# Two full-height logits passes instead of three half-height ones in the attention stage of a hybrid decoder step

**Trace summary.** The page is one execution under the profiler, slowest core; times in us unless marked ns, Lnnn a source line. Parts: engine busy times, 40 slices in busy tenths (PEclk is TensorE's granted clock), DMA queues, the critical chain, the costliest instruction groups (busy, mean ns, idle before and its releaser), DMA issues.

```text
span 2909.2 us, 43506 instructions
## 1 busy us (share of the span) xinstructions
PE 2833.9 (97%) x18231; PEld 2744.3 (94%) x18231; DVE 1350.6 (46%) x1825; ACT 824.3 (28%) x1312; POOL 118.2 (4%) x82
## 2 busy tenths in 40 slices
PE   7999999999999999999999999989999999999998
PEld 7999999999999999888889888879999999999998
DVE  7766344343243344454455544553543442442444
ACT  6665221111111112243333333342221121111121
POOL 1000100000000001200000000001000000000000
PEclk9999999999999999999999999989999999999999
DMA  3113111111111111222211222101111111111112
GB/s 131 37 37 103 40 51 42 55 45 40 51 44 46 52 42 40 69 74 74 67 54 51 81 74 67 52 30 45 44 40 49 51 34 57 44 45 52 44 43 77
DMA packets 88782, 158.11 MB, mean 54 GB/s; under 512 B 17554, under 2 KB 54642, under 8 KB 88466
## 3 DMA queue, kind: packets, MB, share of 16 engines
q1 hardware_dynamic: 88594, 155.33, 17.1%
HBM read 141.60 MB, written 13.70 MB: 53 GB/s over the span
## 4 chain that ended last, share of the span: by engine, by line
PE 94%; DVE 2%; ACT 2%; issue 1%; DMA 0%; DVEq 0%; SPq 0%; ACTq 0%
PE psum L331 79%; PE psum L1045 4%; PE psum L1097 3%; PE psum L1069 2%; PE psum L1084 1%; PE psum L1030 1%; PE psum L1048 1%; DVE SB L1478 0%; DVE PTL L1503 0%; DVE X L1550 0%; PE psum L898 0%; ACT L673 0%; DVE VS L434 0%; PE psum L1014 0%; DMA NF<-nf_scratch 0%
## 5 line engine op out<-in xcount | busy, mean ns | idle before, releaser
L331 PE MATMUL psum<-XH,WH 128*128 128x352 f32 x2904 | 643.2, 330 | 1.9 <-issue 1.9
L331 PE MATMUL psum<-XH,WL 128*128 128x352 f32 x2904 | 629.3, 324 | 0.0
L331 PE MATMUL psum<-XL,WH 128*128 128x352 f32 x2904 | 629.1, 325 | 0.0
L313 ACT ACTIVATE WH<-WR 128x1024 fp32r<-128x1024 f32 (+2 forms) x217 | 215.4, 992 | 1036.6 <-PE psum L331 1024.8
L331 PEld LDWEIGHTS psum<-XH,WL 128*128 128x128 f32 x2904 | 499.5, 188 | 1.6
L331 PEld LDWEIGHTS psum<-XL,WH 128*128 128x128 f32 x2904 | 495.3, 188 | 1.6
L331 PEld LDWEIGHTS psum<-XH,WH 128*128 128x128 f32 x2904 | 490.4, 190 | 4.1 <-issue 2.4
L322 DVE TENSOR_TENSOR WL<-WR,WH 128x1024 fp32r<-128x1024 f32 (+2 forms) x217 | 246.2, 1134 | 11.7 <-ACT WH L313 11.3
L1383 DVE TENSOR_TENSOR X<-psum,X 128x1056 f32<-128x1056 f32 x63 | 79.2, 1258 | 371.1 <-PE psum L331 371.1
L331 PE MATMUL psum<-FYH,WH 128*128 128x352 f32 x1134 | 245.3, 324 | 0.0
L331 PE MATMUL psum<-FYH,WL 128*128 128x352 f32 x1134 | 244.4, 323 | 0.0
(11 more groups left out here) (225 smaller groups left out, 3395.3 us busy)
## 6 DMA issues: line engine op xcount, KB each, us to landing
WR<-in_wfi SPq DMA_DIRECT2D x96, 512.0 KB, 3.5
WR<-in_wfo SPq DMA_DIRECT2D x64, 384.0 KB, 3.0
WR<-in_wa SPq DMA_DIRECT2D x24, 512.0 KB, 3.5
WR<-in_wqkv SPq DMA_DIRECT2D x24, 512.0 KB, 4.6
X<-in_xT SPq DMA_DIRECT2D x16, 528.0 KB, 5.3
CC<-in_ck SPq DMA_DIRECT2D x128, 64.0 KB, 1.8
NF<-nf_scratch SPq DMA_DIRECT2D x16, 512.0 KB, 4.3
CC<-in_cv SPq DMA_DIRECT2D x128, 64.0 KB, 1.9
```

Of the source, the lines that this page charges most:

```text
L313: nc.scalar.activation(WH[:, par, 0:n], WR[:, par, 0:n], ACT.Copy).then_inc(w_hi, 1)
L331: mm = nc.tensor.matmul(psum[0:m, 3 * slot + c, 0:CH], w, x[:, k, c * CH:(c + 1) * CH], start=(k == 0 and part == 0), stop=(k == nk - 1 an ...
```

**Old kernel.**

| | before |
| --- | --- |
| time, median of 3 runs | 2910.74 us (2901.17 to 2910.89) |
| the profiled execution's own time | 2911.0 us |
| its span | 2909.2 us |
| TensorE matmul busy | 2833.9 us (97%) |
| TensorE weight load busy | 2744.3 us (94%) |
| VectorE busy | 1350.6 us (46%) |
| ScalarE busy | 824.3 us (28%) |
| mean granted TensorE clock | 0.981 |
| attention stage | about 1238 to 1950 us |

**Task.**

```python
def one_block(args):                 # one block of 128 queries, all heads
    q_blk, fq_blk, pos_blk = args
    s = jnp.einsum("bqhd,bkhd->bhqk", q_blk, k) * scale
    s = s + fq_blk[..., :, None] - fk_t[:, :, None, :]
    s = jnp.where(kpos[None, :] <= pos_blk[:, None], s, -jnp.inf)
    pr = jax.nn.softmax(s, axis=-1)
    return jnp.einsum("bhqk,bkhd->bqhd", pr, v)
```

**Change tried.** The logits of a head are made in two passes over 128 rows instead of three over 64. A tile QHL of each head holds the high queries in the head's own half of the partitions and the low queries in the other half; KHH holds the high keys in both halves and KLL the low keys in both, the second half copied by a DMA from the first. So QHL x KHH is high x high + low x high, and QHL x KLL is high x low + low x low. The splits of queries and keys go by head, each at a slot of its own in the pair (head 1 in slots 2 and 3, head 0 of the next pair in slots 11 and 15), and the copies of the decode queries go to slot 11. The decode logits come ahead of the transposes of the values. The product with the values keeps its three passes. Tiles are moved to make room: VS shares its place with PTH1, and the last pair has a place of its own for one tile of keys.

```diff
@@ -73,6 +73,7 @@
 BLOCKS = [7, 0, 6, 1, 5, 2, 4, 3]
 UNIT_OF = [None] + [(h, i) for h in range(2) for i in BLOCKS]
 SPLIT_SLOTS = [1, 7, 14]
+Q_SLOT, K_SLOT = 11, 15
 
 KSTEPS = [2, 1, 2] + [1] * 14 + [3, 2]
 
...
@@ -174,17 +176,21 @@
         o = o_y
         QS = at("QS", [P, T], F32, o); o += 4 * T
         KS = at("KS", [P, T], F32, o); o += 4 * T
-        VS = at("VS", [P, T], F32, o); o += 4 * T
-        QH = at("QH", [P, SEQ], F32R, o); o += 4 * SEQ
-        QL = at("QL", [P, SEQ], F32R, o); o += 4 * SEQ
-        KH = at("KH", [P, SEQ], F32R, o); o += 4 * SEQ
-        KL = at("KL", [P, SEQ], F32R, o); o += 4 * SEQ
+        QHL, KHH, KLL = [], [], []
+        for h in range(2):
+            QHL.append(at(f"QHL{h}", [P, SEQ], F32R, o)); o += 4 * SEQ
+            KHH.append(at(f"KHH{h}", [P, SEQ], F32R, o)); o += 4 * SEQ
+        KLL.append(at("KLL0", [P, SEQ], F32R, o)); o += 4 * SEQ
+        KLL.append(at("KLL1", [P, SEQ], F32R, o_x7))
+        KLL1_last = at("KLL1_last", [P, SEQ], F32R, o_y)
         VH = at("VH", [P, NQB, P], F32R, o); o += 4 * SEQ
         VL = at("VL", [P, NQB, P], F32R, o); o += 4 * SEQ
         SB = at("SB", [P, 2, SEQ], F32, o); o += 8 * SEQ
         o_p = o
-        PTH = at("PTH", [P, 2, SEQ], F32R, o); o += 8 * SEQ
-        PTL = at("PTL", [P, 2, SEQ], F32R, o); o += 8 * SEQ
+        PTH = [at("PTH0", [P, SEQ], F32R, o_p), at("PTH1", [P, SEQ], F32R, o_p + 12 * SEQ)]
+        PTL = [at("PTL0", [P, SEQ], F32R, o_p + 4 * SEQ), at("PTL1", [P, SEQ], F32R, o_p + 8 * SEQ)]
+        VS = at("VS", [P, T], F32, o_p + 12 * SEQ)
+        o += 12 * SEQ + 4 * T
         NF = at("NF", [P, SEQ], F32, o); o += 4 * SEQ
         DFc = at("DFc", [P, DK], F32, o); o += 4 * DK
         SEL = at("SEL", [P, 2 * NS], F32, o); o += 8 * NS
...
...
...
...
@@ -521,9 +529,21 @@
             sp.wait_ge(acc_read, J_QKV + 2)
             sp.dma_start(outs["k"][0], KS[:, :]).then_inc(k_out, 16)
 
+            def keys_twice(c, t, h):
+
+                kll = KLL1_last if c == NHP - 1 and h == 1 else KLL[h]
+                sp.wait_ge(k_hi, 2 * c + 1 + h + 4 * t)
+                sp.dma_start(KHH[h][HALF[1 - h], :].bitcast(F32), KHH[h][HALF[h], :].bitcast(F32)
+                             ).then_inc(kh_dup, 16)
+                sp.wait_ge(k_lo, 2 * c + 1 + h + 4 * t)
+                sp.dma_start(kll[HALF[1 - h], :].bitcast(F32), kll[HALF[h], :].bitcast(F32)
+                             ).then_inc(kl_dup, 16)
+
             def pair(c, t):
 
                 hp, u0, last = c + 2 * t, UNITS * c + 2 * UNITS * t, c == NHP - 1
+                if c == 0:
+                    keys_twice(0, 0, 0)
                 sp.wait_ge(acc_read, J_QKV + 3 * c + 3 + 6 * t)
                 sp.dma_start(outs["v"][hp], VS[:, :]).then_inc(v_out, 16)
                 wait(sp, s_read, u0)
@@ -538,6 +558,7 @@
                     load_weights(sp, ins["wqkv"][hp + 1, 2], J_QKV + 3 * c + 5, 6, t)
                     sp.wait_ge(pv_done, u0 + 1)
                     load_cache("ck", hp + 1)
+                keys_twice(c, t, 1)
                 sp.wait_ge(s_read, u0 + 1 + NQB)
                 sp.dma_start(NF[:, :], ins["nf"][2 * hp + 1, :].partition_broadcast(P)).then_inc(nf_ld, 16)
                 if c == NHP - 2:
@@ -547,6 +568,7 @@
                 if not last:
                     sp.wait_ge(acc_read, J_QKV + 3 * c + 5 + 6 * t)
                     sp.dma_start(outs["k"][hp + 1], KS[:, :]).then_inc(k_out, 16)
+                    keys_twice(c + 1, t, 0)
 
             over_pairs(sp, pair)
             for d in range(1, KT):
@@ -793,29 +815,56 @@
             hi_weights(act, J_FG + 3)
             hi_weights(act, J_FG + 4)
 
-            def pair(c, t):
-                hp, u0 = c + 2 * t, UNITS * c + 2 * UNITS * t
-
-                def jq(r):
-                    return J_QKV + 3 * c + r, 6, t
-
-                wait(act, qk_done, u0)
+            def queries_hi(c, t, h):
+
+                act.wait_ge(acc_read, J_QKV + 3 * c + 1 + 6 * t)
+                if c > 0:
+                    act.wait_ge(qk_done, UNITS * (c - 1) + 1 + (h + 1) * NQB + 2 * UNITS * t)
+                nc.scalar.activation(QHL[h][HALF[h], :], QS[HALF[h], 0:SEQ], ACT.Copy).then_inc(q_hi, 1)
+
+            def keys_hi(c, t, h):
+
                 act.wait_ge(acc_read, J_QKV + 3 * c + 2 + 6 * t)
-                nc.scalar.activation(QH[:, :], QS[:, 0:SEQ], ACT.Copy).then_inc(q_hi, 1)
-                nc.scalar.activation(KH[:, :], KS[:, 0:SEQ], ACT.Copy).then_inc(k_hi, 1)
-                wait(act, pv_done, u0)
+                if c > 0:
+                    act.wait_ge(qk_done, UNITS * (c - 1) + 1 + (h + 1) * NQB + 2 * UNITS * t)
+                    act.wait_ge(kh_dup, 16 * (2 * c - 1 + h) + 64 * t)
+                nc.scalar.activation(KHH[h][HALF[h], :], KS[HALF[h], 0:SEQ], ACT.Copy).then_inc(k_hi, 1)
+
+            def values_hi(c, t):
+
+                wait(act, pv_done, UNITS * c + 2 * UNITS * t)
                 act.wait_ge(v_t, 1 + 2 * c + 4 * t)
                 nc.scalar.activation(VH[:, :, :].rearrange("p a b -> p (a b)"), T_ps[:, 0:SEQ],
                                      ACT.Copy).then_inc(v_hi, 1)
                 act.wait_ge(v_t, 2 + 2 * c + 4 * t)
                 nc.scalar.activation(VN[:, :], O_ps[0:NS, 0:P], ACT.Copy).then_inc(vn_rd, 1)
+
+            def pair(c, t):
+                hp, u0 = c + 2 * t, UNITS * c + 2 * UNITS * t
+
+                def jq(r):
+                    return J_QKV + 3 * c + r, 6, t
+
+                if c == 0:
+                    queries_hi(0, 0, 0)
+                    keys_hi(0, 0, 0)
                 for v in range(UNITS + 2):
+                    if v == 2:
+                        queries_hi(c, t, 1)
+                    if v == 3:
+                        keys_hi(c, t, 1)
+                    if v == Q_SLOT and c < NHP - 1:
+                        queries_hi(c + 1, t, 0)
+                    if v == K_SLOT and c < NHP - 1:
+                        keys_hi(c + 1, t, 0)
                     if v < UNITS:
                         rows, n = (2 * NS, DK) if v == 0 else (P, P * (UNIT_OF[v][1] + 1))
                         act.wait_ge(s_read, u0 + v + 1)
                         nc.scalar.activation(SB[0:rows, v % 2, 0:n], SB[0:rows, v % 2, 0:n], ACT.Exp,
                                              bias=nmax[0:rows, v:v + 1], scale=-1.0,
                                              accum_out=lsum[0:rows, v:v + 1]).then_inc(e_done, 1)
+                    if v == 0:
+                        values_hi(c, t)
                     if v == 1:
                         act.wait_ge(t_done, u0 + v)
                         nc.scalar.activation(PTD[:, 0:4 * NS], T_ps[:, 0:4 * NS], ACT.Copy)
@@ -825,7 +874,9 @@
                         n = P * (UNIT_OF[v - 1][1] + 1)
                         act.wait_ge(t_done, u0 + v)
                         act.wait_ge(pv_done, u0 + max(v - 2, 1))
-                        nc.scalar.activation(PTH[:, (v - 1) % 2, 0:n], T_ps[:, 0:n],
+                        if v == 2:
+                            act.wait_ge(v_out, 16 * (c + 1) + 32 * t)
+                        nc.scalar.activation(PTH[(v - 1) % 2][:, 0:n], T_ps[:, 0:n],
                                              ACT.Copy).then_inc(pt_hi, 1)
                     if v >= 2:
                         act.wait_ge(pv_done, u0 + v - 1)
@@ -1033,16 +1084,19 @@
                                          KS[:, SEQ:T], start=False, stop=True,
                                          skip_group_check=True).then_inc(qk_done, 1)
                         return
+                    h, i = UNIT_OF[v]
                     if v == 1:
                         pe.wait_ge(mask_ready, 2)
-                        pe.wait_ge(q_lo, c + 1 + 2 * t)
-                        pe.wait_ge(k_lo, c + 1 + 2 * t)
-                    h, i = UNIT_OF[v]
-                    rows, q, n = slice(HD * h, HD * (h + 1)), slice(P * i, P * (i + 1)), P * (i + 1)
+                    if v in (1, 1 + NQB):
+                        pe.wait_ge(q_lo, 2 * c + 1 + h + 4 * t)
+                        pe.wait_ge(kh_dup, 16 * (2 * c + 1 + h) + 64 * t)
+                        pe.wait_ge(kl_dup, 16 * (2 * c + 1 + h) + 64 * t)
+                    q, n = slice(P * i, P * (i + 1)), P * (i + 1)
+                    kll = KLL1_last if last and h == 1 else KLL[h]
                     for a in range(0, n, 512):
                         b = min(a + 512, n)
-                        for x, y, part in ((QH, KH, 0), (QH, KL, 1), (QL, KH, 2)):
-                            nc.tensor.matmul(S_ps[:, a:b], x[rows, q], y[rows, a:b], start=(part == 0),
+                        for y, part in ((KHH[h], 0), (kll, 1)):
+                            nc.tensor.matmul(S_ps[:, a:b], QHL[h][:, q], y[:, a:b], start=(part == 0),
                                              stop=False, skip_group_check=True)
 
                     nc.tensor.matmul(S_ps[:, n - P:n], identB[:, :], maskB[:, :], start=False, stop=True,
```

(89 more changed lines are left out.)

**Forecast.** The prediction took TensorE's own stream in the attention stage to bound the kernel: 2910.7 - 35 (pass) - 5 (order) + 11 (splits and keys' DMA) = about 2882 us, range 2866 to 2896 us.

**Effect.** The kernel now needs 1.7% less time.

| | before | after |
| --- | --- | --- |
| time, median | 2906.51 us (2901.17 to 2910.89, 4 runs) | 2858.93 us (2855.86 to 2863.89, 4 runs) |
| ratio, 95% interval | | 0.9832 (0.9817 to 0.9848) |
| span of the profiled execution | 2909.2 us | 2862.1 us |
| matmuls | 18231 | 18039 |

The kernel is 1.7% faster, 47.6 us.

What follows compares the result with a forecast made beforehand.

Steps and rivals of the forecast that it cites:

- The removed pass: Attention logits: one of three passes over 73,728 columns goes, 33 us by columns, taken as 35 us off.
- what shortens TensorE's stream shortens the end: Attention stage, about 1238 to 1950 us: TensorE works almost without a break, waiting 8.5 us for row minimum, 4.9 for values.
- Stacking costs nothing per pass: Logits passes: 128 rows instead of 64 add nothing, both 0.45 ns a column.
- The order: Start of a pair: with decode logits first, TensorE has work while the values are evicted, 5 us off.
- The spread splits: VectorE: two subtractions become four, holding TensorE up 1.5 us in each of 7 pairs, 10 us added.
- the keys' DMA: Doubling of the keys by DMA: several slots in which to land, 1 us added, in the first pair.
- the 0.39 us of idle time: VectorE before the reduction behind slot 11: only this much idle, so additions of one to two microseconds hold TensorE up.
- strongest way to the other side: Every split inside the pair stops TensorE in full: 8 x 5.9 = 47 us against 40 saved, 2918 us; slower 0.03.
- The chance for a faster kernel: Whole kernel: faster 0.89, within half a per cent 0.08, slower 0.03.
- the range: Whole kernel's time: 2866 to 2896 us around the predicted 2882 us.

**Why the time fell further than was predicted.**

The measured outcome is 47.6 us, and its main cause is the logits: two passes over 128 rows in place of three over 64 are worth 41.5 us, measured with all else as in the changed kernel (2900.4 us with three half-height passes, 2858.9 us with two full-height ones). The rest is the schedule: 7.5 us by which the kernel with the old logits and the new schedule stands under the kernel before (2907.9 us in the runs beside it). Pass and height were also changed one at a time. Going from three to two passes is worth 23.8 us over 64 rows and 14.5 over 128; going from 64 to 128 rows is worth 26.9 us with three passes and 17.6 with two.

**The removed pass was priced rightly as TensorE's work, but not as time.** The prediction took 35 us for it. A third full-height pass, put back, adds 36.5 us to the logits' own time in the trace. It adds only 14.5 us to the kernel (2873.5 against 2858.9 us): TensorE's idle time in the stage falls by 12.8 us, and the time of the rest of its matmuls by 12. With the pass gone TensorE waits 10.0 us for VectorE's row minimum in the first seven pairs, with it 1.8 us. The prediction said that what shortens TensorE's stream shortens the end; that holds only while the chain through VectorE is the shorter one. This chain holds a DMA too: 3.8 of the 10.0 us are two waits behind a late load of the second head's bias.

**"Stacking costs nothing per pass" was the step that failed.** The prediction compared a 64-row pass with a 128-row one in the steady run, found 0.45 ns a column for both, and gave the height no price. Inside a run of matmuls of one height that is so. But a 64-row run stood between the products over 128 rows ahead of it and the mask over 128 rows behind it, and each change of height costs 0.09 us: from the last logits pass to the mask 0.267 us before and 0.179 after at 384 columns, from a product to the logits 0.152 and 0.063 us on average. In 128 units that is 2 x 0.09 x 128 = 23 us, an estimate (the second pass, 0.28 us behind the first instead of 0.23, comes on top), and the height alone measured 26.9 us with three passes (2900.4 to 2873.5 us) and 17.6 us with two (2876.6 to 2858.9 us). This gain wasn't in the sum at all; it more than made up for what the pass lost to waits. That 41.5 us came out near the 35 of the sum is in part luck: a pass sized too high and a height priced at nothing nearly cancelled. A trace of the kernel before could have told it: the last 384-column pass took 0.26 us to the mask, the middle one 0.18 us to the next pass.

The clock is a second part of the height's gain, and the prediction didn't look at it. The granted clock of whole executions was 0.980 to 0.982 with two passes over 64 rows (4 runs) and 0.977 to 0.983 with three (10 runs), but 0.983 to 0.985 with two over 128 (4 runs) and 0.984 to 0.986 with three (4 runs). As (1 - clock) x time, averaged over the runs, the half-height kernels lost an estimated 56 us to it and the full-height ones 44 to 45. In the traces with three passes even the projection, the same matmuls in both, takes 3.4 us more beside half-height logits. How the 26.9 and 17.6 us divide between the borders and the clock is not shown, nor why the clock goes with the height; no run changed one without the other.

Why a change of height costs 0.09 us is not shown. Within one height the loads of the logits' weights start 0.05 to 0.18 us ahead of their matmuls, beside the matmul before. At the fall to 64 rows the load starts together with its matmul, 0.15 us behind the start of the one before. The Trainium skill, page "TensorE: Matmul & The Clock Gate", section "Step-by-step: what each phase is for", has the next weights loaded while a matmul runs, if the row groups don't conflict or the load goes to the background weight buffer. The traces agree for these loads within one height. That the late load is the reason for the lost 0.09 us fits the fall to 64 rows. It fits the way back less well: the mask's load starts together with its matmul in both kernels, and yet the step to it is 0.09 us shorter where the height stays. No run took the loads apart from the matmuls.

**The order was worth two to four times its price.** The prediction took 5 us, from the wait for the values. With the order undone the changed kernel takes 18.4 us more (2877.3 us), and with the old logits the order is worth 10.8 us. Left out was the second wait of a pair's start: in the kernel before the first logits waited 0.55 to 0.9 us in every pair for the reduction of the decode logits, which two projection steps now cover.

**The spread splits cost less than was taken.** The prediction put 11 us on them (10 for VectorE, 1 for the keys' DMA). Alone, with the old order and the old logits, they, the doubling of the keys and the moved tiles cost 3 us (2911.2 against 2908.2 us). No run shows the DMA's 1 us by itself. The additions have the size that was forecast. VectorE in slot 11 of the changed kernel (start, busy time, and in brackets the idle time before it):

```profile
1551.71 1.22 DVE L1512 TENSOR_TENSOR QHL<-QS,QHL 64x1024 fp32r<-64x1024 f32 x1
1552.96 0.17 DVE L1506 COPY QXd<-QS 64x32 f32<-64x32 f32 x1
1553.05 0.17 DVE L1507 COPY QD<-QS 64x32 f32<-64x32 f32 x1
1553.25 0.18 DVE L1506 COPY QXd<-QS 64x32 f32<-64x32 f32 x1
1553.34 0.17 DVE L1507 COPY QD<-QS 64x32 f32<-64x32 f32 x1
1553.55 0.42 DVE L1551 CUSTOM_DVE_ANT_0 SB<-psum,NF 128x256 f32<-128x256 f32 x1
...
1555.45 1.09 DVE L1578 TENSOR_TENSOR PTL<-psum,PTH 128x896 fp32r<-128x896 f32 x1 [0.25 <-ACT PTH L879]
```

and the same low part of the probabilities in the kernel before:

```profile
1484.62 1.09 DVE L1503 TENSOR_TENSOR PTL<-psum,PTH 128x896 fp32r<-128x896 f32 x1 [1.40 <-ACT PTH L828]
```

1.8 us of work came in ahead of the reduction, and VectorE's wait for ScalarE two steps on shrank from 1.40 to 0.25 us. The prediction looked only at the 0.39 us of idle time right ahead of the reduction; by these rows more slack stood behind it, in the next wait. With the new logits TensorE does wait behind the splits, but for about 0.5 us and not 1.5. The wait behind slot 11, in the same pair:

```profile
1554.04 0.53 PE L1099 MATMUL psum<-KHH,QHL 128*128 128x512 f32 x1 [0.47 <-DVE nmax L1551]
```

Such waits, behind slots 3 and 11, add up to 6.3 us in the first seven pairs. So the prediction's strongest way to the other side, splits that stop TensorE in full for 5.9 us a pair, didn't come about.

In sum: the logits brought 41.5 us where 35 were taken, the order 10.8 where 5 were, and the splits cost 3 where 11 were; all three misses lie on the same side, 20 us together, and the medians of the kernel before were 2906.5 to 2908.2 us, 2 to 4 us under the 2910.7 us from which the sum began. The chance for a faster kernel was well placed, the range wasn't.

**What to carry to other kernels.**

Price a run of narrow-height matmuls by its borders as well as by its columns: the step from the matmul ahead into it and from its last pass to the next full-height one, read start to start. Where a product is made of high and low parts over half the rows, stacking the parts over all rows removes a pass and both borders. And a cut on the busiest engine is worth its full time only up to the slack of the next one: here 36 us of TensorE's work gave 14.5 us, because the chain through VectorE and its DMA took over. And compare the granted clocks before a difference of ten microseconds is put down to matmuls alone.

**What the runs showed of the hardware that was not expected.**

In these traces a matmul sequence that goes from 128 rows to 64 loses 0.09 us at the border, and as much on the way back to 128; while the height stays, 64 and 128 rows run at the same pace (0.23 us from start to start for 512 columns in either). Cutting the rows of the same two logits passes from 128 to 64, with half the arithmetic, made the kernel 17.6 us slower, and 26.9 us with three passes. The granted clock was lower with 64 rows too, 0.977 to 0.983 in 14 runs against 0.983 to 0.986 in 8 runs with 128 rows (new order in all of them); why is open.
